# Woven column order in 13 gate/up tiles, and buffers moved to multiples of 64 bytes

**Profiler page.** The page is one execution under the profiler, slowest core; times in us unless marked ns, Lnnn a source line. Parts: engine busy times, 40 slices in busy tenths (PEclk is TensorE's granted clock), DMA queues, the critical chain, the costliest instruction groups (busy, mean ns, idle before and its releaser), DMA issues.

```text
span 3132.3 us, 41566 instructions
## 1 busy us (share of the span) xinstructions
PE 3056.9 (98%) x16448; PEld 2541.5 (81%) x16448; DVE 1719.8 (55%) x2894; ACT 1187.6 (38%) x1834; POOL 1234.7 (39%) x584
## 2 busy tenths in 40 slices
PE   8999999999999999999999999999999999999999
PEld 7658888886589888778888998888888789878887
DVE  4545676846553553666337866666675458442113
ACT  4543222235544332324336645531223435432222
POOL 4214444532157343334344554444444320144442
PEclk9999999999999999999999999989999999999999
DMA  8204554622135222223333333445553210123331
GB/s 131 64 28 129 173 155 130 192 71 64 58 109 168 81 79 86 78 68 108 108 105 98 112 119 101 135 128 163 186 158 118 82 61 15 41 71 101 98 94 68
DMA packets 480434, 323.88 MB, mean 103 GB/s; under 512 B 102520, under 2 KB 447744, under 8 KB 479728
## 3 DMA queue, kind: packets, MB, share of 16 engines
q1 hardware_dynamic: 475472, 309.60, 33.7%
q0 software_dynamic: 2112, 5.32, 0.5%
q10 hardware_dynamic: 2656, 6.30, 0.5%
HBM read 315.90 MB, written 5.24 MB: 103 GB/s over the span
## 4 chain that ended last, share of the span: by engine, by line
PE 90%; DVE 6%; ACT 2%; issue 1%; POOL 1%; DMA 0%; DVEq 0%; ACTq 0%; POOLq 0%
PE G L2950 13%; PE G L2959 12%; PE G L2960 12%; PE G L2964 12%; PE G L3179 6%; PE G L3180 6%; PE G L3184 6%; PE G L2977 3%; PE G L4082 1%; PE G L3396 1%; PE G L3386 1%; PE G L3733 1%; PE SS L3307 1%; PE G L3333 1%; PE MM L3307 1%
## 5 line engine op out<-in xcount | busy, mean ns | idle before, releaser
L756 POOL TENSOR_TENSOR WL<-raw,WH 128x1024 fp32r<-128x1024 f32 (+1 forms) x520 | 1191.7, 2314 | 1769.9 <-ACT WH L827 1769.8
L827 ACT ACTIVATE WH<-raw 128x1024 fp32r<-128x1024 f32 (+1 forms) x520 | 492.5, 995 | 606.5 <-PE G L3184 413.4
L2959 PE MATMUL G<-hH,WH 128*128 128x512 f32 x1520 | 595.0, 391 | 0.7 <-ACT xtok L1559 0.7
L2960 PE MATMUL G<-hL,WH 128*128 128x512 f32 x1520 | 591.8, 389 | 0.0
L2964 PE MATMUL G<-hH,WL 128*128 128x512 f32 x1520 | 360.1, 389 | 0.0
L2959 PEld LDWEIGHTS G<-hH,WH 128*128 128x128 f32 x1520 | 285.4, 188 | 61.4 <-ACT xtok L1559 0.9
L2964 PEld LDWEIGHTS G<-hH,WL 128*128 128x128 f32 x1520 | 285.3, 188 | 59.3
L2960 PEld LDWEIGHTS G<-hL,WH 128*128 128x128 f32 x1520 | 285.4, 188 | 58.5
L1755 DVE SCALAR_TENSOR_TENSOR acc<-adaw,cvec,acc 128x512 f32<-128x512 f32 x280 | 282.4, 1061 | 4.2
L1779 DVE TENSOR_TENSOR FH<-silu,G 128x512 fp32r<-128x512 f32 x44 | 30.2, 687 | 247.3 <-PE G L2964 192.3
L2950 PE MATMUL G<-hH,WH 128*128 128x512 f32 (+1 forms) x416 | 160.6, 386 | 0.0
(11 more groups left out here) (826 smaller groups left out, 6095.9 us busy)
## 6 DMA issues: line engine op xcount, KB each, us to landing
raw<-ffn_w_in_in SPq DMA_DIRECT2D x264, 256.0 KB, 3.4
adaw<-ada_w_in SPq DMA_DIRECT2D x48, 1024.0 KB, 5.2
raw<-ab_w_in_in SPq DMA_DIRECT2D x128, 256.0 KB, 3.0
raw<-ffn_w_out_in SPq DMA_DIRECT2D x96, 256.0 KB, 2.9
raw<-w_gate_in SPq DMA_DIRECT2D x88, 256.0 KB, 3.3
raw<-w_up_in SPq DMA_DIRECT2D x88, 256.0 KB, 3.4
raw<-w_down_in SPq DMA_DIRECT2D x64, 256.0 KB, 2.8
raw<-w_in_in SPq DMA_DIRECT2D x40, 256.0 KB, 3.3
```

The lines of the kernel that those rows point to most:

```text
L756: nc.gpsimd.tensor_tensor(WL[c % 2][:, cut], raw[c % 2][:, cut], WH[c % 2][:, cut].bitcast(F32), ALU.subtract)\
L827: nc.scalar.activation(WH[c % 2][:, cut], raw[c % 2][:, cut], ACT.Copy).then_inc(weights_hi, 1)
L2959: mm(dst, view(WH[c % 2], k), high, start=(k == 0 and not (joint and i)), stop=False)
L2960: mm(dst, view(WH[c % 2], k), low, start=False, stop=False)
```

**Starting point.**

| what | value |
|---|---|
| measured time, median of 2 runs | 3135.0 us (3133.18 to 3136.82) |
| span of the profiled execution | 3132.3 us |
| TensorE matmul busy | 3056.9 us, 98% |
| TensorE weight load busy | 2541.5 us, 81% (beside the matmuls) |
| VectorE busy | 1719.8 us, 55% |
| GpSimd busy | 1234.7 us, 39% |
| ScalarE busy | 1187.6 us, 38% |
| granted TensorE clock, stretches of 10 us in the last feed-forward | 1.00 |
| share of the chain that ended last, TensorE | 90% |

**Task.**

```python
def swiglu(h, w_in, w_out):
    g, u = jnp.split(h @ w_in, 2, axis=-1)
    return (jax.nn.silu(g) * u) @ w_out
...
x = x + g2 * rmsnorm_2(swiglu(modulate(x, norm_g[l, 2], sh2, sc2), ffn_w_in[l], ffn_w_out[l]),
                     norm_g[l, 3])
```

**Modification.** The base of the kept buffers, the size to which each is rounded, and the start of the arena become multiples of 64 bytes. The second weights' pair, WH1 and WL1, is placed 32 bytes past a multiple of 64, and so is FL of the first feed-forward (the `lay` at `stage`; the other feed-forwards have FL of their own, without that skip). In the last feed-forward ("m"), tiles 4 to 12 and 14, 16, 18 and 20 read their features and write their PSUM tile in another order of the 512 columns: the row is cut into h parts, and w neighbouring columns of each part are taken in turn. Features and output are walked alike, so each column gets the same value.

```diff
-        lowest = (nc.sbuf_base + 31) // 32 * 32
+        lowest = (nc.sbuf_base + 63) // 64 * 64
...
-                start += (size(shape) + 31) // 32 * 32
+                start += (size(shape) + 63) // 64 * 64
...
-        WH = [keep(f"WH{s}", [P, SLOT], F32R) for s in range(2)]
-        WL = [keep(f"WL{s}", [P, SLOT], F32R) for s in range(2)]
+        WH, WL = [], []
+        for made, name, skips in ((WH, "WH", (0, 32)), (WL, "WL", (32, 32))):
+            for s, skip in enumerate(skips):
+                cursor[0] += skip
+                made.append(place(f"{name}{s}", [P, SLOT], F32R, cursor[0]))
+                cursor[0] += size([P, SLOT])
+        cursor[0] += 32
...
-        arena = cursor[0]
+        arena = (cursor[0] + 63) // 64 * 64
...
-        FH, FL, silu, _ = lay(stage, ("FH", [P, QUARTERS[0], T], F32R), ("FL", [P, QUARTERS[0], T], F32R), ("silu", [P, 2, T], F32))
+        FH, at_FL = lay(stage, ("FH", [P, QUARTERS[0], T], F32R))
+        FL, at_silu = lay(at_FL + 32, ("FL", [P, QUARTERS[0], T], F32R))
+        silu, _ = lay(at_silu + 32, ("silu", [P, 2, T], F32))
...
-            def streamed(c, groups, joint=False):
+            def streamed(c, groups, joint=False, walk=lambda rows: rows):
...
-                        mm(dst, view(WH[c % 2], k), high, start=(k == 0 and not (joint and i)), stop=False)
-                        mm(dst, view(WH[c % 2], k), low, start=False, stop=False)
+                        mm(walk(dst), view(WH[c % 2], k), walk(high), start=(k == 0 and not (joint and i)), stop=False)
+                        mm(walk(dst), view(WH[c % 2], k), walk(low), start=False, stop=False)
...
-                        last = mm(dst, view(WL[c % 2], k), X(k)[0], start=False, stop=(k == K - 1 and not (joint and i == 0)))
+                        last = mm(walk(dst), view(WL[c % 2], k), walk(X(k)[0]), start=False, stop=(k == K - 1 and not (joint and i == 0)))
...
+            def woven(parts, run):
+
+                return lambda rows: rows.rearrange("p (h i w) -> p i h w", h=parts, w=run)
+
+            WALKS = {4: woven(2, 16), 6: woven(2, 8), 8: woven(2, 4), 10: woven(2, 2), 12: woven(2, 32), 14: woven(2, 64),
+                     16: woven(4, 16), 18: woven(4, 4), 20: woven(8, 16)}
+            WALKS.update({5: woven(2, 128), 7: woven(4, 8), 9: woven(8, 4), 11: woven(4, 32)})
...
-                            streamed(c, groups)
+                            streamed(c, groups, walk=WALKS.get(t, lambda rows: rows) if n == "m" else lambda rows: rows)
```

**Forecast.** The prediction took TensorE's time per matmul as the bound. It took 3,135 us, the middle of 3,122 and 3,148, allowed some microseconds for short runs in six woven tiles, and forecast 3,138 us, between 3,115 and 3,180.

**Effect.** Run time went up by 1.4%.

The changed kernel takes 3183.1 us (median of 2 runs, 3182.44 to 3183.74) against 3135.0 us: a ratio of 1.0145, 95% interval 1.0126 to 1.0164. It is slower by 48 us as the two medians stand, some 45 us by the ratio, and 3 us above the top of the forecast range. In the experiments, times are medians and differences in us are worked out from the ratio to runs of the kernel before that were taken beside them.

A forecast was written before the change was run, and what follows sets the result against it.

The forecast's parts named there:

- modulo 64: Between hH and the arena: different remainders modulo 64, read as the price of 6.5 ns a matmul in the down projection.
- two readings: Wide matmuls, 6.5 ns: the moving operand's own remainder counts (3,122 us), or weights and moving operand must agree (3,148 us).
- The second: Weights and moving operand need the same remainder: down projection gains 7 us, gate/up loses 15, other hH matmuls 5; 3,148 us.
- The feared case: Six tiles' short runs halve streaming rate: 288 matmuls, 227 ns more, 65 us, 3,202 us; slower by over 2%: 0.08.

**Why the prediction was wrong.**

**What was right.** The prediction held that TensorE sets the time and that its time per matmul goes by where its operands stand. Both are so: TensorE is busy for 98% of the span before and after, and a 512-column fp32r matmul costs 227 or about 233 ns by the distance in SBUF between its weights and its moving operand. Moving every buffer 32 bytes up left the time where it was (3134.1 against 3137.3 us), and bringing the arena to the weights' remainder took the down projection from 233 to 227 ns a matmul and the kernel to 3123.5 us.

**The main cause.** The 32-byte skips between the weights' buffers took three of the four (WH1, WL0 and WL1) off the remainder modulo 256 at which the features hH and hL stand. With the new placement alone, every tile in plain order, the kernel took 3170.1 us, 33 us more than before. With the weights' buffers alone put back in the changed kernel, it took 3140.6 us, with its plain gate/up passes back at 227 ns.

**The step that failed first: modulo 64.** The prediction compared buffers modulo 64. By this WL0, moved by 64 bytes, was still at hH's place, and only the matmuls of odd chunks, half of the products on hH, would slow down, 15 us for the gate/up tiles and 5 for the rest, while half of the down projection gained 7 us: 13 us net. The runs show modulo 256: weights set 256 bytes off stayed at 227 ns, and weights set 128 and 384 off went to 232 or 233. So all products with low weights slowed down as well as those with the high weights of odd chunks, 32 of the 48 matmuls of an average tile in place of 24. The down projection gained nothing (+1.0 us in the trace), since aligning the arena to 64 did not bring it to the weights' remainder modulo 256. In the traces of the changed placement gate/up came to 19.9 us and the other products on hH to 11.7.

**The middle of two readings.** The prediction left open whether the moving operand's own place or the distance counts (3,122 or 3,148 us) and took the middle, 3,135. If one of the two holds, the time is at one of them and not between. The second was the true one, and with the right modulus it gives some 3,162.

**The clock wasn't in the sum.** The mean granted clock fell from 0.989 to 0.984 in the profiles, and it was 0.983 with the placement alone, 0.987 with weights 128 to 384 bytes apart, and 0.988 to 0.989 in the four other profiles, where the weights stand as before. The timed runs say the same: 0.983 and 0.984 for the changed kernel, 0.983 to 0.986 for the placement alone, and 0.986 to 0.992 in 35 runs of the kernel before, in which the time went from 3145.1 us at 0.986 to 3127.8 at 0.992. In the traces 69 us stood at the lower of the two levels (1.2 GHz) before, 104 us in the changed kernel and 109 with the placement alone. Many of these stretches stand where the kernel before has them too; those near 164, 706, 723, 805 and 1706 us of the changed kernel's span it has not, though the woven order alone also had one near 710. Matmuls within 1.5 us of a stretch at the lower level in either trace are 14 to 15 us longer in sum with the changed placement, with or without the woven order, against 2 to 5 us in the four profiles with the weights left or put in place. Of the placement's 37 us in the traces about 27 are the spacings (19.9 for gate/up, and 6.5 ns for two of three of the other 1,752 on hH, 7.6), and the other 10 are put down to the clock. So the lower clock goes with the placement, though it also varies by itself (two of the ten runs with the weights' buffers put back had 0.985 and 0.986); why it goes with the placement stays open. At the opening of the last feed-forward TensorE waits 3.57 us for VectorE's hL in both kernels: before, the clock was granted in full through that wait, and in the changed kernel a stretch of 6.8 us at half speed began within it, 2774.7 us into the span. The Trainium skill, in "TensorE: Matmul & The Clock Gate", Part 1, says that the clock is throttled by default and that activity releases it. The stretch that begins in an idle wait agrees with this, and the same wait at full clock before shows that the wait alone does not decide it here.

**The woven order was undersized.** The prediction allowed nothing visible for runs of 16 or more neighbouring columns and some microseconds for shorter ones. The order alone cost 9 us timed (5 to 12.5), 13.7 us in its trace. Runs of 64 and 128 were free, but two parts in runs of 16 cost 13 ns a matmul and eight parts in runs of 16 cost 12. The feared case, six tiles with short runs at half the rate (65 us), did not come: even runs of 2 elements cost only 100 to 113 ns more than 227, and four parts in runs of 8 cost 4. The Trainium skill, "Advanced Engine Details and Errata", section "Memory Cachelines", says that in PSUM "Every two consecutive elements should be contiguous for best throughput", and that two hits on a line of SBUF's absorb its latency. Runs of two meet both and were still the slowest order here, 327 to 340 ns against 227, so on this kernel that was not enough for full speed.

**The sum as it stands.** In the traces, 19.9 us (gate/up passes at 233 ns), 12.2 (the order: 17.0 in the last feed-forward less the 4.8 of placement in the same tiles), 11.7 (others on hH, some 5 of it beside stretches of lower clock), 1.0 (down projection) and 3.9 (all else) make 48.6 but for rounding; the timed medians differ by 48.1.

**What to carry to other kernels.**

When TensorE is the bound and its matmuls are back to back, as the fp32r matmuls with 512 columns here, compare the remainders of the weights' and the moving operand's start in SBUF modulo 256, not modulo 32 or 64. Align the two to each other, not each to a round number: a pad of 32 bytes inserted in a row of buffers moves all that come after it. When a profile shows the same matmul at two spacings, a run that shifts everything at once tells absolute place from distance cheaply, and forecasting the middle of two readings forecasts neither.

**What the runs showed of the hardware that wasn't expected.**

- The spacing of back-to-back fp32r matmuls with 128x128 weights and 512 columns depends on the distance between weights and moving operand modulo 256: 227 ns at 0, 233 ns with the weights 32, 64 or 96 bytes past or the moving operand 32 past, 232 to 233 at 128, and 229 ns with the moving operand 64 past. Placing every buffer 32 bytes higher changed neither the 227 ns at distance 0 nor the 233 ns of the moving operand 32 past.
- A woven order of the columns, on both the moving operand and PSUM, costs from nothing to 113 ns a matmul, and not by the run's length alone: two parts in runs of 8 cost 16 ns, four parts in runs of 8 only 4, two parts in runs of 4 some 23, and eight parts in runs of 4 some 50. Each pattern stood in one tile of 48 matmuls, and the tile took the same, within 3 ns a matmul (12 ns for runs of 2), in a second kernel with the weights in place. Why they differ so isn't shown.
